# Expert weights as rows of 16 KB, loaded two chunks at a time into aligned pairs of ring slots

**Profiler page.** The page is one execution under the profiler, slowest core; times in us unless marked ns, Lnnn a source line. Parts: engine busy times, 40 slices in busy tenths (PEclk is TensorE's granted clock), DMA queues, the critical chain, the costliest instruction groups (busy, mean ns, idle before and its releaser), DMA issues.

```text
span 1632.9 us, 20002 instructions
## 1 busy us (share of the span) xinstructions
PE 1571.2 (96%) x7652; PEld 900.2 (55%) x7652; DVE 410.0 (25%) x865; ACT 277.4 (17%) x521; POOL 6.2 (0%) x15
## 2 busy tenths in 40 slices
PE   9999999999999999999999999989999999999996
PEld 8666767888888757743444333324444443333333
DVE  1564244222223232531212111111112121111112
ACT  2223131111113233310111111100111111111012
POOL 0000000000000000000000000000000000000000
PEclk9999999999999999999999999999999999999999
DMA  9523775644443244199999999999999999999995
GB/s 388 238 103 129 306 289 226 262 154 148 149 147 103 97 155 165 58 407 421 392 422 422 422 422 422 422 421 421 421 395 422 422 422 422 422 422 422 422 422 223
DMA packets 71618, 512.30 MB, mean 314 GB/s; under 512 B 8032, under 2 KB 8176, under 8 KB 9744
## 3 DMA queue, kind: packets, MB, share of 16 engines
q1 hardware_dynamic: 70704, 507.71, 76.6%
q0 software_dynamic: 864, 3.89, 0.7%
HBM read 510.51 MB, written 1.05 MB: 313 GB/s over the span
## 4 chain that ended last, share of the span: by engine, by line
PE 74%; DMA 20%; DVE 3%; ACT 2%; issue 1%; SPq 0%; ACTq 0%; DVEq 0%
PE bank L1040 25%; PE bank L549 14%; DMA ring<-in_up_w 10%; PE bank L798 9%; DMA ring<-in_down_w 9%; PE bank L807 5%; PE bank L1019 4%; PE bank L1136 3%; PE bank L1073 2%; PE bank L658 2%; DMA ring<-in_gate_w 2%; PE bank L1057 1%; PE bank L587 1%; PE bank L614 1%; DVE squares L1705 1%; PE bank L557 1%
## 5 line engine op out<-in xcount | busy, mean ns | idle before, releaser
L1040 PE MATMUL bank<-ring,probs_slab 128*64 128x512 f32 x2928 | 668.9, 598 | 28.3 <-DMA ring<-in_gate_w 12.2
L1040 PEld LDWEIGHTS bank<-ring,probs_slab 128*64 128x64 f32 x2928 | 194.7, 136 | 420.8 <-issue 330.9
L798 PE MATMUL bank<-normed,ring 128*128 128x256 f32 x704 | 153.7, 379 | 0.0
L798 PEld LDWEIGHTS bank<-normed,ring 128*128 128x128 f32 x704 | 133.7, 190 | 19.0 <-issue 0.8
L2006 DVE TENSOR_TENSOR normed<-bank,big_slab 128x512 f32<-128x512 f32 x31 | 21.4, 691 | 433.1 <-PE bank L1057 433.1
L549 PE MATMUL bank<-normed,ring 128*128 128x256 f32 x448 | 98.5, 380 | 0.8 <-ACT normed L1277 0.8
L549 PEld LDWEIGHTS bank<-normed,ring 128*128 128x128 f32 x448 | 84.2, 190 | 15.1 <-issue 2.8
L549 PE MATMUL bank<-mixed_slab,ring 128*128 128x256 f32 x384 | 83.6, 380 | 2.8 <-ACT mixed_slab L1296 2.8
L1840 DVE SCALAR_TENSOR_TENSOR big_slab<-bank,par,big_slab 128x255 f32<-128x255 f32 x88 | 42.4, 482 | 166.3 <-ACT big_slab L1411 158.7
L549 PEld LDWEIGHTS bank<-mixed_slab,ring 128*128 128x128 f32 x384 | 72.7, 190 | 13.6 <-issue 3.0
L807 PE MATMUL bank<-big_slab,ring 128*128 128x256 f32 x352 | 77.6, 379 | 0.0
(11 more groups left out here) (314 smaller groups left out, 1173.8 us busy)
## 6 DMA issues: line engine op xcount, KB each, us to landing
ring<-in_down_w SPq DMA_DIRECT2D x128, 1024.0 KB, 23.3
ring<-in_up_w SPq DMA_DIRECT2D x126, 1024.0 KB, 22.1
ring<-in_gate_w SPq DMA_DIRECT2D x124, 1024.0 KB, 21.1
ring<-in_front_w SPq DMA_DIRECT2D x97, 1024.0 KB, 6.3
residual<-in_x SPq DMA_DIRECT2D x4, 256.0 KB, 5.0
memory_slab<-in_mem SPq DMA_DIRECT2D x1, 1024.0 KB, 15.9
context_slab<-in_ctx POOLq DMA_DIRECT2D x1, 1024.0 KB, 9.7
memory_slab<-in_gate_w SPq DMA_DIRECT2D x1, 1024.0 KB, 8.9
```

The costliest lines, as they stand in the source:

```text
L798: mm = pe.matmul(bank[bank_at][:, half * T:(half + 1) * T], w[:, (half * DC + k) * P:(half * DC + k + 1) * P], H[:, k, :], start=(k == 0), ...
L1040: mm = pe.matmul(to[half * SLOTS:(half + 1) * SLOTS, :], tokens(k), weights[:, i * D + half * HALF:i * D + (half + 1) * HALF], start=(k == ...
```

**Old kernel.**

- median of 3 runs: 1638.33 us (1634.4 to 1638.52)
- the profiled execution, its own time: 1634.72 us
- its span: 1632.9 us
- PE busy: 1571.2 us, 96%
- moved by DMA: 512.30 MB, 71618 packets
- queue of SyncE: 70704 packets, 507.71 MB, 76.6% of 16 engines

**Reference program.**

```python
def moe(h, w_router, b_router, w_gate, b_gate, w_up, b_up, w_down, b_down):
    logits = jnp.dot(h, w_router) + b_router
    top_logit, top_idx = lax.top_k(logits, 4)
    gates = jax.nn.softmax(top_logit, axis=-1)
    ...
    def expert_block(args):             # blocks of the tokens that chose expert e
        xb, e = args
        g = jnp.minimum(xb @ w_gate[e] + b_gate[e], 7.0)
        u = jnp.clip(xb @ w_up[e] + b_up[e], -7.0, 7.0)
        act = g * jax.nn.sigmoid(1.702 * g) * (u + 1)
        return act @ w_down[e] + b_down[e]
    ...
    # gathered back per token, weighted by its gates and added up
```

**Patch.** The three expert tensors are stored as 2 x [128 x 16 KB] for each expert in place of 4 x [128 x 8 KB], so that a partition's data for two neighbouring chunks are contiguous. One transfer then brings 2 MB into two neighbouring slots. It is issued when both slots are free, and both chunks wait on the one semaphore of the pair. The first expert chunk goes to slot 2 instead of slot 1, so that pairs begin at even slots. The stash and the last two chunks of the last expert are still loaded singly, out of the new rows. The front's loads are as before.

```diff
+FIRST_SLOT = 2
+LAST_CHUNK = EXPERT_CHUNKS - 1 - STASH
...
-            def load_part(w, e, c, n):
-                sp.dma_start(ring[:, n % RING, :], w[e, c]).then_inc(chunk_here[n % RING], 16)
+            def slot_of(r):
+                return (r + FIRST_SLOT) % RING
+
+            def load_pair(w, e, p, r):
+                slot = slot_of(r)
+                sp.dma_start(ring[:, slot:slot + 2, :], w[e, p].rearrange("p (c n) -> p c n", c=2))\
+                    .then_inc(expert_here[slot], 16)
+
+            def load_one(to, w, e, c, here):
+                at = (c % 2) * TILES * P
+                sp.dma_start(to, w[e, c // 2][:, at:at + TILES * P]).then_inc(here, 16)
...
-            def load_at(at, w, e, c):
-                n = at if at < STASHED.start else at - STASH
-                if n < RING:
-                    full(sp, STREAM[FRONT + n - RING])
+            def front_in(slot):
+                return STREAM[FRONT - 1 - (FRONT - 1 - slot) % RING]
+
+            def pair_at(at, w, e, p):
+                r = at if at < STASHED.start else at - STASH
+                if r < RING:
+                    full(sp, front_in(slot_of(r)))
+                    full(sp, front_in(slot_of(r + 1)))
                 else:
-                    freed = n - RING if n - RING < STASHED.start else at - RING
-                    sp.wait_ge(s_chunk, freed + 1)
-                load_part(w, e, c, FRONT + n)
+                    freed = r - RING if r - RING < STASHED.start else at - RING
+                    sp.wait_ge(s_chunk, freed + 2)
+                load_pair(w, e, p, r)
...
                 for part, (w, e) in enumerate(((gate_w, now), (up_w, now), (down_w, before))):
-                    for c in range(PART):
-                        sp.wait_ge(s_chunk, (at - 1) * ITEM_CHUNKS + (part * PART + c + 2 * PART + 1 - RING))
-                        load_part(w, e, c, FRONT + 2 * PART + PART * part + c - STASH)
+                    for p in range(2):
+                        c = 2 * PART + part * PART + 2 * p
+                        sp.wait_ge(s_chunk, (at - 1) * ITEM_CHUNKS + (c + 2 - RING))
+                        load_pair(w, e, p, c - STASH)
             last = ordered(EXPERTS - 1)
-            for c in range(PART):
+            r = EXPERT_CHUNKS - PART - STASH
+            sp.wait_ge(s_chunk, EXPERT_CHUNKS - PART + 2 - RING)
+            load_pair(down_w, last, 0, r)
+            for c in (2, 3):
                 sp.wait_ge(s_chunk, EXPERT_CHUNKS - PART + c - RING + 1)
-                load_part(down_w, last, c, FRONT + 2 * PART + c - STASH)
+                load_one(ring[:, slot_of(r + c), :], down_w, last, c, expert_here[slot_of(r + c)])
...
+            def in_ring(r, moved=0):
+                slot = (r + FIRST_SLOT) % RING
+                if r == LAST_CHUNK:
+                    pe.wait_ge(expert_here[slot], 16)
+                else:
+                    pe.wait_ge(expert_here[slot - slot % 2], moved + 16 * (r // RING + 1))
+                return ring[:, slot, :]
...
     def experts(w):
-        return w[0].reshape(EXPERTS, PART, 2, P, D).transpose(0, 1, 3, 2, 4)\
-            .reshape(EXPERTS, PART, P, 2 * D)
+        return w[0].reshape(EXPERTS, PART // 2, 4, P, D).transpose(0, 1, 3, 2, 4)\
+            .reshape(EXPERTS, PART // 2, P, 4 * D)
```

More of the change, by code:

```diff
@@ L53 @@
 PLACES = EXPERTS + 2
+FIRST_SLOT = 2
+LAST_CHUNK = EXPERT_CHUNKS - 1 - STASH
+assert STASH % 2 == 0 and STASHED.start % 2 == 0
 assert RING == ITEM_CHUNKS and DOUBLE % 2 == 0 and STATIC < DOUBLE and STATIC % 2
@@ L274, in build_program @@
         chunk_here = [sem(f"chunk_here{i}") for i in range(RING)]
+        expert_here = [sem(f"expert_here{i}") for i in range(RING)]
         product_done = sem("product_done")
@@ L429, in _ @@
                 opening += [(down_w, at - 1, c) for c in range(PART)]
-            def load_at(at, w, e, c):
-                n = at if at < STASHED.start else at - STASH
-                if n < RING:
-                    full(sp, STREAM[FRONT + n - RING])
-                else:
-                    freed = n - RING if n - RING < STASHED.start else at - RING
-                    sp.wait_ge(s_chunk, freed + 1)
-                load_part(w, e, c, FRONT + n)
+            def front_in(slot):
[5 more added lines that the diff above has]
+                    full(sp, front_in(slot_of(r + 1)))
+                else:
+                    freed = r - RING if r - RING < STASHED.start else at - RING
+                    sp.wait_ge(s_chunk, freed + 2)
+                load_pair(w, e, p, r)
             def load_opening(places):
-                for at in places:
+                for at in places[::2]:
                     w, place, c = opening[at]
-                    load_at(at, w, expert_at(place), c)
+                    pair_at(at, w, expert_at(place), c // 2)
             load_opening(range(RING - 4))
@@ L455, in _ @@
                 w, place, c = opening[at]
-                sp.dma_start(stash[i], w[expert_at(place), c]).then_inc(stash_here[i], 16)
+                load_one(stash[i], w, expert_at(place), c, stash_here[i])
             load_opening(range(RING - 4, STASHED.start))
@@ L465, in _ @@
             for part, (w, e) in enumerate(((gate_w, now), (up_w, now), (down_w, before))):
-                for c in range(PART):
-                    load_at(len(opening) + part * PART + c, w, e, c)
+                for p in range(2):
+                    pair_at(len(opening) + part * PART + 2 * p, w, e, p)
             with sp.Fori(STATIC + 1, EXPERTS) as at:
@@ L484, in _ @@
                     for part, w in enumerate((gate_w, up_w, down_w)):
[L485 to L488, removed]
+                        for p in range(2):
+                            at = PART * part + 2 * p
+                            sp.wait_ge(s_chunk, i * ITEM_CHUNKS + (EXPERT_CHUNKS + at + 2 - RING))
+                            load_pair(w, e, p, EXPERT_CHUNKS + at - STASH)
             for j in range(4):
@@ L1032, in expert_product @@
                     else:
[L1033 to L1036, removed]
+                        weights = in_ring(at - (0 if turns is None and at < STASHED.start else STASH),
+                                          0 if turns is None else turns * 16)
                     for i in range(2):
@@ L1129, in wide_product @@
                 for c in range(PART):
-                    n = FRONT + first + c - STASH
-                    pe.wait_ge(chunk_here[n % RING], 16 * (n // RING + 1))
-                    weights = ring[:, n % RING, :]
+                    weights = in_ring(first + c - STASH)
                     for i in range(2):
```

**Effect.** The edit hardly moved the run time (-0.21%).

| | kernel before | changed kernel |
|---|---|---|
| median | 1637.91 us (22 runs) | 1634.43 us (22 runs) |
| ratio of the times, 95% interval | | 0.9979, [0.9972, 0.9985] |
| packets of the SyncE queue | 70704 | 43632 |
| rate in 1300-1600 us | 422 GB/s | 428 GB/s |

The change makes the kernel faster by 0.21%, some 3.5 us. The forecast was -10 us. The two profiled spans are nearly equal (1632.9 and 1633.0 us), because the profile of the kernel before comes from one of its fastest executions: in it the granted clock is 1.00 in 220-240 and in 700-720 us, where the profile after shows 0.91. That profiled execution had a mean clock of 0.998 and took 1634.72 us; the two executions of the changed kernel with the same mean clock took 1630.92 and 1630.95 us, 3.8 us less.

What follows compares the result with a forecast made beforehand. The prediction took the DMA engines streaming expert weights at 422 GB/s, about 694 to 1611 us, as the bound. Packets -14, later start +1.8 and paired landing +1.8 gave about -10 us: 1629 us, range 1621 to 1642 us.

Steps and rivals of the forecast that it cites:

- the price of handling chunks in twos: Waiting for two slots at the stream's start, +1.8 us, and for a whole pair at its end, +1.8 us.
- The stream is the bound, and becomes denser: About 694 to 1611 us: DMA engines bound at 422 GB/s; half the packets for the same bytes make the stream denser.
- a third of a crude bound: Fixed cost per packet taken as 8.5 ns, a third of the 26 ns upper bound from a line through two means.
- The saving counts over all 366 MB: Whole expert stream: 38 ns saved per engine and megabyte, over 366 megabytes 14 us off.
- The later start, 1.8 us: Near 693 us the stream's start waits for PE to free two slots instead of one, +1.8 us.
- case for the other side: Memory or ports limit 422 GB/s: nothing saved, waits stay, 1643 us; chance of slower by over 0.3%: 0.14.
- a little lost: In the case for the other side: a loss without its own size wherever slots come free in pairs.
- The landing in twos at the end, 1.8 us: End of stream: the chunk taken at 1600.52 must also wait for the pair's landing, at 1603.01, +1.8 us.
- The combine and the last four chunks: Behind the last landing: they follow without a gap, so the +1.8 us reaches the kernel's end.

Runs made afterwards that it cites:

- a second pair of kernels: Changed kernel with four passes written out, all pairs: 1637.48 us, 1.0004; the same with nine pairs as single loads at three places: 1634.87 us, 0.9979.

**Why the prediction came out too low.**

The likeliest case was 1629 us, some 10 us less; measured were 1634.4 us, 3.5 us less. The direction was right, and so was the mechanism of a stream that becomes denser. Two terms of the sum were not: the saving was counted in stretches where PE's work sets the time, and the price of handling chunks in twos was set too low.

The main cause of the outcome: rows of 16 KB bring the stream of expert weights from 422 to 428 GB/s, and that took 10.0 us off the end; handling the chunks in twos gave 6.6 us back. The forecast had 14 and 3.6 us. In the traces, from the first expert chunk to the last down product, the same two are 9.3 and 5.4 us, once 1.65 us for a dip of the clock are added to the kernel before. With the wait for two slots alone, on the old loads, the kernel took 1641.9 us (ratio 1.0028, +4.6 us); with 2 MB transfers on top, but rows of 8 KB, 1644.5 us (1.0040, +2.0 us more); with the long rows as well, 1634.4 us (0.9979).

- **The stream is the bound, and becomes denser.** Right for most of the way. A chunk of 1 MB was to save 38 ns; it saves 36.8 ns (126.58 MB against 128.48 MB in the same 300 us). The price was a third of a crude bound, so this was partly luck. What carries it was only half right: I had given completions and rows the same price. With completions halved and rows left at 8 KB the rate did not move (126.60 MB), so it is 9.2 ns for each row on its engine (four rows fewer per chunk and engine) and nothing that shows for a completion. The Trainium skill, DMA: Bandwidth & Descriptors, section "Why small descriptors are slow (HBM only)", names a fixed cost of about 3 cycles for each packet and 32 bytes of metadata for each operation. An estimate from that page: of 256 beats of 32 bytes for 8 KB, half of 3 cycles is 0.6%, and half of 32 bytes in 8192 is 0.2%, together 0.8%. The measurement, 1.5%, is larger and decides.
- **The saving counts over all 366 MB: the step that failed first.** It was to be 14 us and the end saw 10.0. Where the ring is full, PE's work sets when the stream goes on, and a denser stream only stands idle sooner. That holds from the start of the experts to the stash, the six chunks that are kept outside the ring (121.9 us to the first chunks of expert 5 at either rate, and PE waits there for no load), and from the last wait ahead of expert 16, which has a pass of double width, near 1104 us, to about 1211 us. The first stretch holds 44 of the 366 chunks (loads 12 to 55 of the ring), the second about 43 (107 us at 2.485 us); the other 279, at 0.037 us, make 10.3 us by this estimate.
- **The later start, 1.8 us, because the stream waits for two free slots at first.** The wait is there: the kernel before was at 287 GB/s 3.1 us behind its first expert chunk (694-696 us), the changed kernel at 90 GB/s 2.9 us behind (696-698 us). But it costs nothing at the end, by the same fact: the ring is full again at the stash, and PE has waited for no load until then.
- **What the forecast lacked.** The same wait comes at each later restart from a full ring, and from there the stream becomes the bound again. Behind the stash and behind the expert of double width the restart came 1.7 us later against PE's work (from 6.14 to 4.43 us ahead of expert 5, and from 2.15 to 3.84 us behind the start of expert 18). The wait for two slots alone made the stretches behind the two restarts 1.8 and 1.25 us longer in the trace, and the kernel 4.6 us slower by the medians. The rate by slices showed both places beforehand: 392 and 395 GB/s among slices of 422. The prediction's case for the other side named them as "a little lost", and put no sum on it.
- **The landing in twos at the end, 1.8 us.** Right in kind, a little less in size: with the last three pairs as single loads the stretch from expert 18 to the last down product is 1.2 us shorter, in a second pair of kernels 1.4 us. These slots were then also freed singly. The combine and the last four chunks were to follow without a gap; PE in fact waits 0.70 us for ACT ahead of the combine, in both kernels alike, so the term doesn't change by it.

Open: the middle step of +2.0 us lies within the intervals of its two runs. Single loads behind the expert of double width restarted the stream 1.7 us sooner without a shorter time to the last down product, so the cost of that second restart rests on one run. The three places named (1.8, 1.25 and 1.2 to 1.4 us) make up 4.3 to 4.5 of the 6.6 us; where the rest goes isn't shown.

The Trainium skill, DMA: Bandwidth & Descriptors, section "Where 436 GB/s comes from", gives 435.2 GB/s as the ceiling of the ports into SBUF. The traces stay under it: 422 GB/s is 97.0% of it and 428 GB/s 98.4%. The same section has the memory side bind transfers from HBM near 358 GB/s; the 428 GB/s of this kernel, which runs on one core, lie above that.

**What to carry to other kernels.**

A denser stream is worth its rate only where the stream is the bound: leave out every stretch in which the ring fills up, since PE's work sets the time there. Loading in larger units can cost up to one small unit of compute each time the bound passes from PE to the stream (two slots must be free; here 1.8 and 1.25 us for a unit of 1.77 us), and again where compute waits for the last loads (both halves must have landed; 1.2 to 1.4 us). So look for these passages in the rate by slices before adding up. When the layout can give longer rows, try to have them without coarser waits; here the rows brought 10 us and the waits took 6.6.

**What the runs showed of the hardware.**

- Halving the number of completions (1,933 to 974 small packets in 300 us) moved the rate by nothing that can be seen, 126.58 to 126.60 MB; halving the rows moved it by 1.5%.
- The granted clock falls from the upper level (2.4 GHz) to the lower (1.2 GHz) for a few microseconds at the same places in some executions and not in others. In the changed kernel it is 0.50 in 713-715 us and 1.00 again from 716 us; PE had been busy without a gap from 708.85 us, behind a wait of 0.74 us for DVE. In the profile of the kernel before, the same wait is 0.71 us and the clock stays at 1.00. The 10 us rows with such a dip show 0.83: 710-720 us in seven of the eight profiles, 230-240 us in four. The dip near 713 us cost 1.65 us (121.9 against 120.25 us). It doesn't come from the change alone, as 38 of 47 executions of the kernel before have a mean clock of 0.995 to 0.997, and 9 have the 0.998 of its profile; but it hides a good part of the change's 3.8 us when two single profiles are compared.
- Writing a few passes of the loops out put a gap of 1.6 to 2.8 us, with no semaphore behind it, between the last combine and the final norm, far from the passes themselves. With all loads as in the changed kernel the time went from 0.9979 to 1.0004 of the kernel before. In the two profiles the stretch behind the last down product's start takes 29.1 us instead of 25.0: 2.8 us are this gap, and most of the rest a dip of the clock in that execution. The cause of the gap wasn't tried.
